# Eight instead of six chunks of the input projection in the split part ahead of HGRN

### What is the reference?

```python
h = rmsnorm(x, attn_norm[l])
proj = jnp.einsum('bsd,de->bse', h, w_in[l])          # 256 x 2048 times 2048 x 6704
hq, hf, hi, hg, nq, kc, vc, ksl, vsl, kwn, vwn, gr = jnp.split(proj, split_at, axis=-1)
y_hg = hgrn2_mixer(hq, hf, hi, hg, lower_bounds[l], hg_out_norm[l])   # o = rmsnorm(o) * silu(hg)
y_nsa = nsa_mixer(nq, kc, vc, ksl, vsl, kwn, vwn, gr, ...)            # compressed, selected, window branches
y_nsa = rmsnorm(y_nsa, nsa_out_norm[l])
y = jnp.concatenate([y_hg, y_nsa], axis=-1)
x = x + jnp.einsum('bse,ed->bsd', y, w_out[l])
x = x + hier_moe(rmsnorm(x, ffn_norm[l]), ...)
return rmsnorm(x, final_norm)
```

### What was edited?

The output gate's two chunks (6 and 7) move from the last two places of the order to the seventh and eighth, and `EARLY` goes from 6 to 8, so that both are computed in split form ahead of HGRN. `CMP_AT` is now the number of full chunks, so the compression pieces follow all chunks of `LATE`. `LATE` has 24 pieces, all in the first 27 places, spread as before; the places behind them hold no piece. `TAIL` holds only the 48 gate columns. The loads follow the same order.

```diff
-ORDER = [2, 3, 0, 1, 4, 5, 10, 11, 12, 8, 9, 6, 7, GATE_CH]
-CMP_AT = 11
-EARLY = 6
+ORDER = [2, 3, 0, 1, 4, 5, 6, 7, 10, 11, 12, 8, 9, GATE_CH]
+CMP_AT = IN_CH
+EARLY = 8
...
         LATE = [("proj", q, i) for q in range(EARLY, CMP_AT) for i in range(PP)]
         LATE += [("cmp", n, i) for n in range(2) for i in range(2)]
-        LATE += [("proj", CMP_AT, i) for i in range(PP)]
...
             dense = PLACES * 3 // 4
-            n = len(LATE) - PP
-            if place < dense:
-                return LATE[place * n // dense:(place + 1) * n // dense]
-            return LATE[n + (place - dense) // 2:][:1] if (place - dense) % 2 == 0 else []
+            n = len(LATE)
+            return LATE[place * n // dense:(place + 1) * n // dense]
...
-                if q == CMP_AT:
-                    for n, w in enumerate((cmp_w1_k, cmp_w1_v)):
-                        v = w[0].rearrange("(m p) n -> p m n", p=P)
-                        for i in range(2):
-                            load(CMP_PIECE + 2 * n + i, v[:, 8 * i:8 * i + 8, :], 256)
                 for i in range(PP):
                     load(first_piece(q) + i, win_v[:, 4 * i:4 * i + 4, ch * NCH:(ch + 1) * NCH], NCH)
+            for n, w in enumerate((cmp_w1_k, cmp_w1_v)):
+                v = w[0].rearrange("(m p) n -> p m n", p=P)
+                for i in range(2):
+                    load(CMP_PIECE + 2 * n + i, v[:, 8 * i:8 * i + 8, :], 256)
```

### What does the profiler show before the change?

One profiled execution on the slowest core, in us unless ns is written; L12 is line 12 of the kernel. 1 busy time (PEld: TensorE's weight loads), 2 busy tenths in 40 slices (PEclk: granted clock), 3 DMA queues, 4 the chain that ended last, 5 costly groups with the idle time before them and its releaser, 6 DMA issues.

```text
span 1647.6 us, 16497 instructions
## 1 busy us (share of the span) xinstructions
PE 1502.6 (91%) x6525; PEld 794.3 (48%) x6532; DVE 453.5 (28%) x683; ACT 294.7 (18%) x473; POOL 80.5 (5%) x90
## 2 busy tenths in 40 slices
PE   6999999999979988899989998989999889998985
PEld 5787555566548767533335432335333335332331
DVE  4842131242356755201111210121110122110112
ACT  5543020132155343110001000001000001000001
POOL 2000113112010020000000000000000000000000
PEclk9999999999999988899999999999999999999998
DMA  8555233343412147699999999999999999999994
GB/s 278 188 193 179 102 106 125 102 141 115 137 42 91 64 136 264 270 390 421 421 421 421 421 421 421 421 421 422 379 422 421 421 421 421 420 422 421 421 421 166
DMA packets 98219, 489.88 MB, mean 297 GB/s; under 512 B 8385, under 2 KB 12689, under 8 KB 47969
## 3 DMA queue, kind: packets, MB, share of 16 engines
q1 hardware_dynamic: 96912, 484.68, 73.8%
q0 software_dynamic: 944, 4.07, 0.9%
q10 hardware_dynamic: 288, 0.07, 0.0%
HBM read 486.70 MB, written 2.10 MB: 297 GB/s over the span
## 4 chain that ended last, share of the span: by engine, by line
PE 78%; DMA 13%; DVE 5%; ACT 2%; issue 1%; POOL 0%; SPq 0%; POOLq 0%; DVEq 0%; ACTq 0%
PE bank L1121 22%; PE bank L754 12%; DMA ring<-in_moe_w_up 11%; PE bank L1171 10%; PE bank L1154 7%; PE bank L716 4%; PE bank L1098 4%; PE bank L717 4%; PE bank L718 4%; PE bank L902 2%; PE bank L872 1%; DMA ring<-in_moe_w_down 1%; PE bank L1020 1%; PE bank L993 1%; PE bank L774 1%
## 5 line engine op out<-in xcount | busy, mean ns | idle before, releaser
L1121 PE MATMUL bank<-ring,xg 128*64 128x512 f32 x2048 | 461.0, 596 | 33.2 <-DMA ring<-in_moe_w_up 18.4
L1121 PEld LDWEIGHTS bank<-ring,xg 128*64 128x64 f32 x2048 | 150.9, 137 | 323.5 <-issue 262.5
L1171 PE MATMUL bank<-ring,scr 128*64 128x512 f32 x1024 | 234.7, 610 | 21.7 <-ACT scr L1460 13.7
L754 PE MATMUL bank<-ring,xt 128*128 128x512 f32 x448 | 196.8, 593 | 0.6 <-ACT proj L1246 0.6
L1926 DVE TENSOR_TENSOR proj<-proj,bank 128x512 f32<-128x512 f32 x128 | 87.9, 687 | 266.1 <-PE bank L1154 265.4
L1171 PEld LDWEIGHTS bank<-ring,scr 128*64 128x64 f32 x1024 | 79.0, 140 | 160.7 <-issue 153.7
L754 PEld LDWEIGHTS bank<-ring,xt 128*128 128x128 f32 x448 | 83.1, 190 | 95.5 <-issue 94.7
L1154 PE MATMUL bank<-scr 128*128 128x512 f32 x256 | 114.1, 599 | 1.5 <-DVE scr L1917 1.5
L716 PE MATMUL bank<-w_hi,x_hi 128*128 128x512 f32 x192 | 76.0, 396 | 7.0 <-DVE w_lo L304 7.0
L1917 DVE COPY scr<-bank 128x512 f32<-128x512 f32 x32 | 20.6, 685 | 217.3 <-PE bank L1171 217.3
L1154 PEld LDWEIGHTS bank<-scr 128*128 128x128 f32 x256 | 47.3, 190 | 68.1 <-issue 68.1
(11 more groups left out here) (269 smaller groups left out, 1411.7 us busy)
## 6 DMA issues: line engine op xcount, KB each, us to landing
ring<-in_moe_w_gate SPq DMA_DIRECT2D x128, 1024.0 KB, 19.0
ring<-in_moe_w_up SPq DMA_DIRECT2D x128, 1024.0 KB, 20.6
ring<-in_moe_w_down SPq DMA_DIRECT2D x128, 1024.0 KB, 19.3
ring<-in_w_in SPq DMA_DIRECT2D x52, 1024.0 KB, 4.8
ring<-in_w_out SPq DMA_DIRECT2D x16, 1024.0 KB, 5.7
scr<-in_x SPq DMA_DIRECT2D x2, 1024.0 KB, 6.2
ring<-in_cmp_w_k SPq DMA_DIRECT2D x2, 1024.0 KB, 5.3
ring<-in_cmp_w_v SPq DMA_DIRECT2D x2, 1024.0 KB, 5.8
```

Of the source, the lines that this page charges most:

```text
L754: last = pe.matmul(proj_bank(q, tau)[:, :], XT[:, c, tau * P:(tau + 1) * P], slot(first_piece(q) + i, NCH)[:, c % 4, :], start=c == 0, sto ...
L1121: last = pe.matmul(bank[w][64 * u:64 * u + 64, :], xg[:, c, (2 * i + u) * SLOTS:(2 * i + u + 1) * SLOTS], expert_slot(k)[:, cc * NCH:(cc + ...
L1171: last = pe.matmul(bank[2 + n][64 * u:64 * u + 64, :], hT[:, c, 64 * u:64 * u + 64], expert_slot(k)[:, n * NCH:(n + 1) * NCH], start=c == ...
```

### How long did it take before?

| | |
|---|---|
| time, median of 3 (lowest, highest) | 1650.25 us (1646.38, 1653.92) |
| the profiled execution: time, span | 1649.54 us, 1647.6 us |
| granted TensorE clock, mean | 0.977 |
| TensorE matmul busy | 1502.6 us (91%) |
| VectorE, ScalarE, GpSimd busy | 453.5, 294.7, 80.5 us |
| chain that ended last | PE 78%, DMA 13%, DVE 5%, ACT 2% |
| split part of the projection | about 19 to 157 us |
| HGRN with plain pieces between its steps | about 160 to 425 us |
| compressed scores, last chunk, NSA gates | about 425 to 470 us |

### Did it help?

The kernel needs nearly the same time, 0.29% less.

The changed kernel takes 1644.43 us (median of 20 runs, 1643.51 to 1648.27) against 1649.46 us before (20 runs, 1643.47 to 1655.37). The ratio is 0.9971 (95% interval 0.9959 to 0.9982), so 4.8 us less (3.0 to 6.8). A second set on another occasion gave 0.9960 (0.9947 to 0.9973). The profiled execution took 1647.04 us with a span of 1645.1 us and a mean granted clock of 0.971.

The account below looks back on a forecast made before the run. TensorE was taken to set the pace in all three places touched: 43.6 - 24.5 - 25.9 = -6.8 us, inherited by everything behind, giving 1644 us with a range of 1638 to 1651.

Parts of the forecast that it names:

- The split part: Split part ahead of HGRN: eight added pieces of 24 matmuls, 5.45 us each, add 43.6 us on a busy TensorE.
- The end of HGRN: Four plain pieces, 27.5 us, leave the end of HGRN; 2 to 4 us return as waits, about 24.5 us gained.
- Behind the scores: Four plain pieces leave behind the compressed scores: 25.9 us gained of 27.8, the rest being softmax wait laid bare.
- The danger named: Thinner HGRN end and score wait lower TensorE's clock; with 3 us steps, some 15 us given back, 1657 us.

### Why the prediction of about 6 us less was right, and what moved around it

The main cause: eight pieces of the input projection change from plain float32, 6.9 us each, to split products, 5.49 us each, and both places that they leave give back nearly their whole length. By the traces the two chunks add 43.9 us ahead of HGRN (a chunk takes 21.95 us), HGRN shrinks from 264.4 to 239.0 us (-25.4), and the stretch from HGRN's outputs to the transposes of its final product from 52.3 to 26.7 us at full clock (-25.5). That is -7.0 us. Measured were -4.8 us (interval -6.8 to -3.0) in 20 runs and -6.6 (-8.7 to -4.5) in 11 others. That the forecast of 1644 us came within 0.5 us of the median of 1644.43 is in part luck: it started from 1650.25 us, a median of three runs that lay 0.8 us above that of 20, and single executions of the changed kernel reach from 1640.9 to 1648.3 us.

That the form makes the gain, and not the move, is shown by the kernel in which the same two chunks stand early but as plain float32: 1653.13 us, 4.1 us slower than before and 9.2 us slower than the changed kernel. In its trace the eight plain pieces took 55.1 us where the split ones take 43.9. Without the cheaper form the move loses, since the waits that the pieces had covered are then paid for with nothing.

Point by point:

- The split part, forecast at 43.6 us from 24 matmuls of 0.227 us a piece: 43.9 us. Right; TensorE was busy for all of the window there.
- The end of HGRN, where 2 to 4 of the 27.5 us were forecast to come back as waits: 2.1 us did. The unfilled steps stay near TensorE's own work. One starts its product at 429.77 us and the next at 432.24, so 2.5 us a step instead of the 2.2 seen before, with waits of 0.17 and 0.91 us for VectorE's products of the decays. The other 1.0 us of the 2.1 lies in gaps too short to be named.
- Behind the scores, forecast to shrink by 25.9 us: 25.5 us. The gate projection fitted into the softmax wait, and what remains of the wait was 3.96 us in the traces at full clock.
- The danger named, a lower clock behind the thinner stretches, which with steps of 3 us would give back some 15 us: its mechanism is there, its size was far too large. The steps did not grow to 3 us. A lower clock was there in the profiled execution, 0.73 from 440 to 485 us, and cost it 3.4 us: 1.7 behind the scores and 1.7 in the attention units. A second execution of the same kernel had 0.89 and none of that loss, and its span was 6.1 us shorter. One trace of the kernel before has a dip behind HGRN too (0.91 from 425 to 445 us, against 1.00 in the other), so a single dip does not need the waits that the change lays bare. But after the change more of the span runs at the lower clock: over all executions of one set the mean granted clock was 0.9765 before the change (33), 0.9734 after it (11; 0.9736 in the 20 of the other set) and 0.9770 with six idle matmuls put into the waits of the changed kernel (11). Between the two levels of 1.2 and 2.4 GHz these means are, as an estimate, 78, 87 and 76 us of the span at the lower level. Some 10 us more at half the rate cost 5 us at most, and less where TensorE would have waited anyway: the gate projection took 2.7 us more in the execution with the dip (6.38 against 3.66), and the wait behind it was as much shorter (1.25 against 3.96). What it costs in the median is not shown, nor which waits do it, since five of those six matmuls stood in waits that the kernel before has as well. The kernel with the filled waits, whose clock is that of the kernel before, took 1643.69 against 1643.9 us, and a difference of 1 or 2 us would be hidden in the scatter.

The Trainium skill's page "TensorE: Matmul & The Clock Gate", Part 1 (The HAM clock gate), says that the array runs at one of two rates, 1.2 or 2.4 GHz, and that the lower is the default which activity releases. The traces agree as far as they go: the same matmuls of the output projection start 0.43 us apart in one execution of the kernel before and 0.23 in the other. The compressed-score matmuls of the changed kernel took 4.24 us in one execution and 3.65 in the other.

The Trainium skill's page "FP8 and Floating Point Precision", TensorE Precision Notes, says that true float32 takes four passes through the array. Three products against four passes would be an estimate of 0.75; the traces have 5.49 against 6.9 us, 0.80, so the split form gains somewhat less than that.

What stays open: the two halves of the change, each alone, came to -1.6 us (-3.8 to +0.5; the chunk from behind the scores) and +0.2 us (-2.1 to +2.5; the chunk from the end of HGRN), where their traces' moved work sums to about -3.6 and -3.5. Both profiled executions had 3.2 us more in the turn of the attention output, 20.4 instead of 17.2 us, a stretch that neither changes; the kernel before had 17.2 once and 20.4 once, the changed kernel 17.2 both times. These 3.2 us are the clock: the granted clock of the stretch is 0.75 or 0.76 in the three traces with 20.4 us and 0.87 to 0.90 in the others. Over all their executions the halves had mean clocks of 0.9744 (the kernel before beside it 0.9765) and 0.9739 (0.9758), so they too ran at the lower level more often than the kernel before. That the lower clock is what is missing, about 2 us in the first half, 3.7 in the second and 0.4 to 2.2 in the whole change, fits in direction, but no run separates it from chance between the sets.

### What carries over to other kernels?

When filler work is moved out of waits, price it twice: at its cost in the new place and at the length that the old place really gives back, which is the filler less the wait under it. Here the old places gave back 50.9 of 55 us, because the unfilled steps of HGRN were already near TensorE's own time and the gate projection took up part of the wait behind the scores, and the move paid only since the new place had a cheaper form of the product. Before reading a difference of a few microseconds from two traces, take both apart at the same instructions and set aside the stretches where only the granted clock differs. Then compare the mean granted clock over all executions of both kernels, since a change that lays waits bare can move it although single dips occur without the change too.

### What did the runs show that I had not expected?

The same instructions differ between executions by steps, and the steps are the granted clock. The turn of the attention output took 17.2 us in five of the traces in the table and 20.4 us in three, and nothing between; its clock was 0.87 to 0.90 in the five and 0.75 to 0.76 in the three. The stretch of output projection and router took 74.3 to 74.5 us in six, at 0.82, and 70.9 to 71.0 in two, at 0.88 to 0.89. HGRN, at a clock of 1.00 in all of them, repeated to 0.01 us (264.40 twice before, 239.01 and 239.02 after).
